# One program from routing to the end, and a buffer for every tile in the last stage, in a hybrid decoder step

**Profile.** How to read it: one execution, slowest core, us unless ns; L and a number is a source line. 1 busy time by engine, 2 the same in 40 slices (tenths; PEclk the granted TensorE clock), 3 DMA queues, 4 the chain that set the end, 5 groups by cost and what they waited for, 6 DMA issues and landing times. The chain is left out here.

```text
span 1465.4 us, 24091 instructions
## 1 busy us (share of the span) xinstructions
PE 1268.1 (87%) x9162; PEld 894.7 (61%) x9162; DVE 633.4 (43%) x1518; ACT 372.8 (25%) x748; POOL 111.2 (8%) x272
## 2 busy tenths in 40 slices
PE   0899998989999899988787886999995299999976
PEld 0566785767678788655364553555553188888842
DVE  0401314445354646366866764467336212121117
ACT  3401200121212224244545552222212011111113
POOL 0500000000000001020000000000000111111022
PEclk9999998999999999999898988999997599999999
DMA  7521101010020106667786969999840679999746
GB/s 207 205 111 51 58 29 43 30 31 30 0 88 1 60 3 215 229 249 260 287 299 237 318 231 380 334 355 348 299 152 19 208 250 304 297 304 299 251 174 231
DMA packets 163717, 274.02 MB, mean 187 GB/s; under 512 B 19041, under 2 KB 78178, under 8 KB 163618
## 3 DMA queue, kind: packets, MB, share of 16 engines
q1 hardware_dynamic: 141072, 221.90, 44.6%
q0 software_dynamic: 11104, 38.28, 7.3%
q10 hardware_dynamic: 11442, 12.51, 2.7%
HBM read 235.55 MB, written 37.09 MB: 186 GB/s over the span
## 5 line engine op out<-in xcount | busy, mean ns | idle before, releaser
L973 PE MATMUL bank<-arena 128*128 128x352 f32 x768 | 237.6, 468 | 0.0
L973 PEld LDWEIGHTS bank<-arena 128*128 128x128 f32 x768 | 146.8, 194 | 80.2 <-issue 5.2
L976 PE MATMUL bank<-arena 128*128 128x256 f32 (+1 forms) x864 | 195.2, 383 | 0.6 <-issue 0.6
L976 PEld LDWEIGHTS bank<-arena 128*128 128x128 f32 (+1 forms) x864 | 155.0, 182 | 33.0 <-issue 5.7
L1546 DVE STREAM_TRANSPOSE arena<-arena 128x512 f32<-128x512 f32 x256 | 156.2, 677 | 21.4 <-DMA arena<-in_cache_k_dram 21.0
L1962 PEld LDWEIGHTS bank<-arena 128*128 128x128 f32 x1024 | 142.6, 192 | 9.2 <-issue 9.2
L1962 PE MATMUL bank<-arena 128*128 128x160 f32 x1024 | 143.7, 302 | 1.9 <-DVE arena L2047 1.9
L1250 PE MATMUL bank<-arena 128*128 128x512 f32 x256 | 119.7, 611 | 7.5 <-DMA arena<-in_w_out_dram 7.5
L1095 PE MATMUL bank<-arena,tab 128*32 128x256 f32 x1024 | 71.3, 426 | 19.8 <-ACT arena L779 13.1
L1250 PEld LDWEIGHTS bank<-arena 128*128 128x128 f32 x256 | 46.9, 193 | 60.8 <-issue 53.0
L719 ACT ACTIVATE arena<-bank 128x352 f32<-128x352 f32 x48 | 22.2, 463 | 224.5 <-PE bank L973 224.5
(11 more groups left out here) (306 smaller groups left out, 1474.6 us busy)
## 6 DMA issues: line engine op xcount, KB each, us to landing
arena<-in_cache_k_dram SPq DMA_DIRECT2D x256, 256.0 KB, 4.7
arena<-in_cache_v_dram SPq DMA_DIRECT2D x256, 256.0 KB, 3.9
arena<-in_expert_w_dram SPq DMA_DIRECT2D x48, 1024.0 KB, 8.6
arena<-in_w_in_dram SPq DMA_DIRECT2D x14, 1024.0 KB, 5.1
expert_scratch<-route POOLq DMA_DIRECT2D x40, 256.0 KB, 5.6
expert_scratch<-arena ACTq DMA_DIRECT2D x16, 512.0 KB
out_dram<-arena SPq DMA_DIRECT2D x12, 512.0 KB, 2.9
arena<-in_x_prompt_dram SPq DMA_DIRECT2D x4, 1024.0 KB, 10.9
```

The source lines that it names most:

```text
L973: mm = nc.tensor.matmul(bank(g)[:, 0:N3], w[:, k, c * P:(c + 1) * P], hT[:, k * TOK + n * N3:k * TOK + (n + 1) * N3], start=(k == 0), stop ...
L976: mm = nc.tensor.matmul(bank(g)[0:ROWS[c], 0:256], tok(hT, k, c), w[:, k, :], start=(k == 0), stop=(k == KC - 1))
```

**Old kernel.**

| what | before |
|---|---|
| time, median of 3 runs | 1472.09 us (1469.22 to 1472.66) |
| profiled execution, its own time | 1467.2 us |
| profiled execution, span | 1465.4 us |
| PE busy | 1268.1 us, 87% of the span |
| DVE busy | 633.4 us, 43% |
| ACT busy | 372.8 us, 25% |
| POOL busy | 111.2 us, 8% |

**Computes.**

```python
def hier_moe(h, wg, bg, we, be, w1, w3, w2):
    ...
    gate = p_top * jax.nn.softmax(top_l, axis=-1)
    expert_id = g_idx * EXPERTS_PER_GROUP + e_idx
    combine = jnp.sum(jax.nn.one_hot(expert_id, N_EXPERTS, dtype=f32) * gate[..., None], axis=1)
    y = jnp.zeros(t.shape, f32)
    for e in range(N_EXPERTS):
        he = jax.nn.silu(t @ w1[e]) * (t @ w3[e])
        y = y + combine[:, e:e + 1] * (he @ w2[e])
    return y.astype(h.dtype).reshape(shp)
...
        x = x + mixed @ w_out[l]
        x = x + hier_moe(rmsnorm(x, norm2_w[l]), ...)
...
    y_prompt = rmsnorm(xp, final_norm_w)
    y_sample = rmsnorm(xs, final_norm_w)
```

**Modification.** The barriers, the clearing of the semaphores and the second program go: each engine runs on from the routing into the experts, waiting on counts of a common semaphore (`routing`) for what it needs. The drain and the wait of all engines ahead of the last stage go as well; GpSimd waits for the stores to the scratch alone. The last stage has nine buffers for either gathered row instead of rings of five, the second set over the expert weights' slots, and GpSimd issues all 18 gathers without a wait between them. TensorE adds the first four residuals ahead of the gathers. The scales are computed for two tiles at a time, and ScalarE's table for the square root is loaded by a dummy operation after the experts. Several semaphores of the earlier stages are merged without another order of the work; the moved bodies of the expert loop are unchanged and left out here.

```diff
-        YBUF = 5
-        ya = [take(D, T0 + i * D) for i in range(YBUF)]
-        yb = [take(D, T0 + (YBUF + i) * D) for i in range(YBUF)]
-        fw = take(D, T0 + 2 * YBUF * D)
+        ya = [take(D, T0 + i * D) for i in range(TILES)]
+        yb = [take(D, C0 + i * D) for i in range(TILES)]
+        fw = take(D, T0 + TILES * D)
...
-        def phase_end(eng, k):
-
-            eng.drain().then_inc(sem("phase"), 1)
-            eng.wait_ge(sem("phase"), 5 * k)
...
+        ROUTING = {"group": 1, "pair": 2, "counts": 3, "slots": 4, "experts": 6, "ids": 7, "gates": 8}
+
+        GATHERED = [("knat_out0", 48), ("knat_out1", 32), ("knat_out2", 32), ("knat_out3", 32), ("zeros_out", 32 * (2 * PAIRS - SURE) * TR // P)] + [(f"yg{i}", 0) for i in range(5, TILES)]
+
+        block = ctx.enter_context(nc.Block())
...
+            turns = sp.value_load(more_i[0:1, 0:1], min_val=1, max_val=PAIRS - 1)
+            with sp.Fori(0, turns) as t:
...
+            for i in range(TILES):
+                sp.wait_ge(sem("xh_ready"), TILES + i + 1)
+                dst = ys_v if i == TILES - 1 else yp_v[:, i, :]
+                sp.dma_start(dst, ya[i][0:ROWS[i], :]).then_inc(sem("state_out"), 16)
+            sp.wait_ge(sem("state_out"), 16 * (H + TILES))
...
+            pool.wait_ge(sem("routing"), ROUTING["ids"])
+            def gather(t, s):
+                n = t * 2 + s
...
+            gather(0, 0)
+            gather(0, 1)
+            turns = pool.value_load(more_i[0:1, 0:1], min_val=1, max_val=PAIRS - 1)
+            with pool.Fori(0, turns) as t:
+                for s in range(2):
+                    pool.wait_ge(sem("xgT_ps"), t * 2 + s + 1)
+                    gather(t + 1, s)
+            pool.wait_ge(sem("ye_out0"), turns * 32 + 64)
+            pool.wait_ge(sem("ye_out1"), turns * 32 + 64)
+            pool.sem_inc(sem("seen"), 1)
+            for i in range(TILES):
+                for c, buf in enumerate((ya, yb)):
+                    pool.indirect_dma_start(out=buf[i][0:ROWS[i], :], out_offset=None, in_=ye_d,
+                                            in_offset=bass.IndirectOffsetOnAxis(ap=slot_i[0:ROWS[i], c * TILES + i:c * TILES + i + 1], axis=0)).then_inc(sem(GATHERED[i][0]), 16)
...
+            act.wait_ge(sem("routing"), ROUTING["experts"])
+            turns = act.value_load(more_i[0:1, 0:1], min_val=1, max_val=PAIRS - 1)
...
+            nit = turns + 1
+            with act.Fori(0, nit) as t:
+                for s in range(2):
+                    silu(t, s)
+                    results(t, s)
+            act.wait_ge(sem("ye_out0"), nit * 32 + 32)
+            act.wait_ge(sem("ye_out1"), nit * 32 + 32)
+            act.dma_start(fw, final_norm_w.rearrange("(a n) -> a n", a=1).broadcast_to([P, D])).then_inc(sem("vecs"), 16)
+            nc.scalar.activation(att[:, 0:1], epsc, ACT.Sqrt)
+            for i in range(TILES):
+                r = ROWS[i]
+                act.wait_ge(sem("x1_ready"), 20 + i + 1)
+                nc.scalar.activation(yb[i][0:r, :], ya[i][0:r, :], ACT.Square, accum_out=ss[0:r, i:i + 1]).then_inc(sem("ss1"), 1)
+                if i % 2 or i == TILES - 1:
+                    j = i - i % 2
+                    act.wait_ge(sem("ss1"), TILES + i + 1)
+                    nc.scalar.activation(rstd[0:r, j:i + 1], ss[0:r, j:i + 1], ACT.Sqrt, scale=1.0 / D, bias=epsc[0:r, :]).then_inc(sem("rms1"), 1)
...
+            pe.wait_ge(sem("routing"), ROUTING["experts"])
+            pe.sem_inc(sem("ye_ps"), 6)
+            pe.sem_inc(sem("h_ps"), 2)
+            turns = pe.value_load(more_i[0:1, 0:1], min_val=1, max_val=PAIRS - 1)
...
+            flip_rows(0, 0)
+            with pe.Fori(0, turns) as t:
+                pair(t, True)
+            pair(turns, False)
+            def residual(i):
+                r = ROWS[i]
+                for n in range(2):
+                    nc.tensor.matmul(ps[2 * (i % 4) + n][0:r, :], ident[0:r, 0:r], x1[i][0:r, n * 512:(n + 1) * 512], start=True, stop=False)
+
+            pe.wait_ge(sem("xT_s"), turns * 6 + 9)
+            residual(0)
+            pe.wait_ge(sem("ye_a"), turns * 4 + 6)
+            pe.wait_ge(sem("ye_v"), turns * 2 + 3)
+            residual(1)
+            residual(2)
+            residual(3)
+            for i in range(TILES):
+                r = ROWS[i]
+                if i == 0:
+                    pe.wait_ge(sem("routing_act"), 3 + TILES)
+                pe.wait_ge(sem(GATHERED[i][0]), GATHERED[i][1] + 32)
+                for n in range(2):
+                    mm = nc.tensor.matmul(ps[2 * (i % 4) + n][0:r, :], diag2[0:r, i * P:i * P + r], yb[i][0:r, n * 512:(n + 1) * 512], start=False, stop=True)
+                mm.then_inc(sem("x1_ps"), 1)
+                if i + 4 < TILES:
+                    pe.wait_ge(sem("x1_ready"), 20 + i + 1)
+                    residual(i + 4)
...
-        block_a.__exit__(None, None, None)
-
-        KEPT = ("wexp0", "wexp1", "wthr0", "wthr1", "wdown0", "wdown1")
-        nc.all_engine_barrier()
-        nc.clear_and_free_semaphores([v for k, v in sems.items() if k not in KEPT])
-        for name in [k for k in sems if k not in KEPT]:
-            del sems[name]
-        part[0] = "_b"
-        nc.all_engine_barrier()
-
-        block = ctx.enter_context(nc.Block())
...
-            phase_end(sp, 1)
-            for i in range(TILES):
-                sp.wait_ge(sem("y_ready"), i + 1)
-                dst = ys_v if i == TILES - 1 else yp_v[:, i, :]
-                sp.dma_start(dst, ya[i % YBUF][0:ROWS[i], :]).then_inc(sem(f"y_out{i % YBUF}"), 16)
-            for i in range(YBUF):
-                sp.wait_ge(sem(f"y_out{i}"), 16 * len(range(i, TILES, YBUF)))
...
-            phase_end(pool, 1)
-
-            for i in range(TILES):
-                if i >= YBUF:
-                    pool.wait_ge(sem("ssf"), i - YBUF + 1)
-                    pool.wait_ge(sem(f"y_out{i % YBUF}"), 16 * (i // YBUF))
-                for c, buf in enumerate((ya, yb)):
-                    pool.indirect_dma_start(out=buf[i % YBUF][0:ROWS[i], :], out_offset=None, in_=ye_d,
-                                            in_offset=bass.IndirectOffsetOnAxis(ap=slot_i[0:ROWS[i], c * TILES + i:c * TILES + i + 1], axis=0)).then_inc(sem(f"yg{c}{i % YBUF}"), 16)
...
-            phase_end(act, 1)
-            act.dma_start(fw, final_norm_w.rearrange("(a n) -> a n", a=1).broadcast_to([P, D])).then_inc(sem("fw"), 16)
-            for i in range(TILES):
-                r = ROWS[i]
-                act.wait_ge(sem("x2_ready"), i + 1)
-                nc.scalar.activation(yb[i % YBUF][0:r, :], ya[i % YBUF][0:r, :], ACT.Square,
-                                     accum_out=ss[0:r, i:i + 1]).then_inc(sem("ssf"), 1)
-                act.wait_ge(sem("ssf"), i + 1)
-                nc.scalar.activation(rstd[0:r, i:i + 1], ss[0:r, i:i + 1], ACT.Sqrt, scale=1.0 / D, bias=epsc[0:r, :]).then_inc(sem("rmsf"), 1)
...
-            phase_end(pe, 1)
-
-            for i in range(TILES):
-                r = ROWS[i]
-                if i >= 4:
-                    pe.wait_ge(sem("x2_ready"), i - 3)
-                for n in range(2):
-                    nc.tensor.matmul(ps[2 * (i % 4) + n][0:r, :], ident[0:r, 0:r], x1[i][0:r, n * 512:(n + 1) * 512], start=True, stop=False)
-                pe.wait_ge(sem(f"yg1{i % YBUF}"), 16 * (i // YBUF + 1))
-                for n in range(2):
-                    mm = nc.tensor.matmul(ps[2 * (i % 4) + n][0:r, :], diag2[0:r, i * P:i * P + r], yb[i % YBUF][0:r, n * 512:(n + 1) * 512], start=False, stop=True)
-                mm.then_inc(sem("mixed"), 1)
...
-            phase_end(dve, 1)
-
-
-            dve.wait_ge(sem("fw"), 16)
-
-            ch2 = Chain(dve, sem("dve_last"))
-
             def combine(i):
                 r = ROWS[i]
-                dve.wait_ge(sem(f"yg0{i % YBUF}"), 16 * (i // YBUF + 1))
-                dve.wait_ge(sem("mixed"), i + 1)
-                a_ = ya[i % YBUF][0:r, :]
+                dve.wait_ge(sem("x1_ps"), 17 + i + 1)
                 for n in range(2):
-                    last = V.scalar_tensor_tensor(out=a_[:, n * 512:(n + 1) * 512], in0=a_[:, n * 512:(n + 1) * 512], scalar=gate1[0:r, i:i + 1],
+                    last = V.scalar_tensor_tensor(out=ya[i][0:r, n * 512:(n + 1) * 512], in0=ya[i][0:r, n * 512:(n + 1) * 512], scalar=gate1[0:r, i:i + 1],
                                                   in1=ps[2 * (i % 4) + n][0:r, :], op0=ALU.mult, op1=ALU.add)
-                last.then_inc(sem("x2_ready"), 1)
-
+                last.then_inc(sem("x1_ready"), 1)
+
+            def scales(i):
+                r, j = ROWS[i], i - i % 2
+                dve.wait_ge(sem("rms1"), TILES + j // 2 + 1)
+                ch.step(mean_eps(ss[0:r, j:i + 1], D))
+                inverse(rstd[0:r, j:i + 1], ss[0:r, j:i + 1])
+
+            def result(i):
+                r = ROWS[i]
```

(188 more changed lines are left out.)

93 lines of the change are left out of this document (7 added, 86 removed).

**Outcome.** New time over old: 0.9946, so faster.

| what | before | after |
|---|---|---|
| time, median of 13 runs each | 1470.39 us (1464.51 to 1477.19) | 1462.32 us (1459.55 to 1466.63) |
| ratio to before, 95% interval | | 0.9946 (0.9933 to 0.9959) |
| profiled execution, its own time | 1467.2 us | 1460.45 us |
| profiled execution, span | 1465.4 us | 1458.6 us |
| PE busy | 1268.1 us | 1269.8 us |

The kernel became 8 us faster, not the 19 us forecast. The two spans were cut at four points that both traces have: the last index cast of the routing, VectorE's last copy of an expert result, the first combine of the last stage, and the end.

The account below looks back on a forecast made before the run. Where the change acts, two waits were taken as the bound, not TensorE: one ahead of the experts, one in the last stage. 1472.1 - 11 - 8 = 1453 us, range 1447 to 1460.

Parts of the forecast that it names:

- The middle, 11 us: Between routing and experts: GpSimd's first index copy starts at about 1144.9 instead of 1156.45 us; 11.5 us go, 11 taken.
- The expert weights, loaded at the same time: At the experts' start: weights load beside the gather, as they did before; 11 us taken where 11.5 go from the path.
- The last stage, 8 us saved: From first combine to end: 37.6 us falls to 28.2, saving 9.4; 8 us taken because last tiles may land late.
- The step that failed: Last stage: with a buffer per tile, VectorE's own work remains, 24.2 us plus 4 us for scales, 28.2 us.
- The buffers: Last stage: with a buffer for each tile, GpSimd's 17.1 us of waiting for stores to free buffers goes.
- Late tiles by shared DMA engines: Last stage: all gathers in one go share DMA engines with stores; last tiles may land some microseconds late.
- A clock that recovers late: Experts: TensorE's clock, at half in the gap, recovers late; six slots lose 42 us, giving 1495 us; slower given chance 0.02.

**Why the prediction was wrong.**

The direction was right and the size was not: 1453 us was forecast, with 1447 to 1460, and 1462.32 was measured. The forecast had two terms, 11 us saved where the two programs meet and 8 us in the last stage.

*The middle, 11 us: right.* The forecast said that without the barriers between the two programs GpSimd could go as soon as the indices are there, 11.5 us earlier. It did: its first index copy started 0.38 us behind the last index cast in place of 11.88. The stretch from the last index cast to the end of the experts fell by 12.2 us, and by 11.4 us in a kernel that has only the one program and keeps the old last stage (1460.53 us). The expert weights, loaded at the same time, did not take it back: TensorE's first transpose came 9.8 us behind GpSimd's first index copy, and 10.3 us before the change.

*The last stage, 8 us saved: wrong, 4.9 us lost.* The step that failed is the one that said that, once each tile has a buffer, VectorE's own work remains and sets the pace, 28.2 us for nine tiles. It counted VectorE's work and never walked TensorE's new order. In the changed kernel TensorE multiplies the second gathered rows of tile i by their gates, then waits for VectorE's combine of tile i, since the residual of tile i+4 goes into the same PSUM banks, and only then comes to the product of tile i+1, whose rows and banks are free. So VectorE's combine, TensorE's residual and TensorE's product stand in one chain, 1.41 + 1.98 + 1.73 and hand-overs = 5.19 us a tile for the first five tiles, where the kernel before took 3.43. **That order on TensorE is the main cause of the missing gain**: with the residual moved behind the next product, and nothing else changed, the last stage fell from 45.1 to 34.1 us and the kernel to 1452.99 us, 0.9875 of before. Doubling the residual instead made the kernel 9.6 us slower than the change, as work on the critical path must.

The Trainium skill has the rule in "TensorE: Matmul & The Clock Gate", section "Step-by-step: what each phase is for": only weight loads are pulled ahead, and "The MATMULs themselves stay in program order". The traces agree: in the changed kernel the product of tile 1 started 9.3 us after the gather of its rows was issued (1407.65 to 1416.95), behind the waiting residual, while with the residual moved behind it the same product had ended 8.7 us after the issue (1401.40 to 1410.09).

*The buffers: right in kind.* It was forecast that GpSimd's 17.1 us of waiting for stores would go, and it went. The kernel before with nine buffers and nothing else took 1463.98 us, 0.9942 of its time, and its last stage 35.7 us in place of 40.2. In the changed kernel with the residual moved the last stage takes 34.1 us, a saving of 6 us where 8 were forecast: TensorE's two products of 1.72 us each then set the pace for most tiles, which the sum of VectorE's work alone does not hold. That this kernel took 1452.99 us, the time that was forecast, is in part luck: 12 and 6 us were saved in place of 11 and 8.

*Late tiles by shared DMA engines: not the cause.* The forecast allowed some microseconds for gathers and stores that share the DMA engines. With all 18 gathers in one go and the residual moved, tiles came every 3.44 us while 398 GB/s moved.

*A clock that recovers late: small, and elsewhere.* The forecast's way to a slower time was a clock of TensorE that stays low in the experts. It did not show: the granted clock was at 1.00 within 10 us of the first transpose, by 1176 us before and by 1166 us after. In the last stage it fell to 0.53 for 3.6 us after TensorE's pauses, and one product took 1.8 us longer. With the residual moved TensorE had no pauses from the first combine on, and the clock stayed in full.

The account, in us: -12.2 in the middle; -1.2 up to the first combine, which belongs to the one execution, as four further kernels, two of them with the same opening of the last stage, took 15.1 to 15.5 us there, and before took 15.2; +4.9 in the last stage: +8.2 up to the combine of tile 5 (27.73 against 19.54 us from that of tile 0), of which some 1.8 are the clock, and -3.3 after it. Of the latter the buffers make 2.1, as the kernel before with nine buffers took 18.5 us there and without them 20.6; the rest was not taken apart.

**What to carry to other kernels.**

When a change frees one engine, walk the order of every engine that feeds it, one instruction at a time: an instruction that waits for the consumer of the last tile, put ahead of the ready work of the next tile, chains the engines, and buffers for every tile cannot undo that. Put the refill of a freed buffer or bank behind the next tile's product, so that its wait runs beside work. A barrier costs what its last engine does before it reaches it: here, as read from the traces, SyncE's issue of weights, some 9 of 11.5 us.

**What the runs showed of the hardware.**

The part of the kernel ahead of the routing's last cast is the same work in all kernels here, but took 1139.50 to 1150.46 us in six profiled executions. A gain of a few us is therefore better read from stretches that both traces have than from two spans.

In the changed kernel TensorE's granted clock fell from 1.00 to 0.53 for 3.6 us. Ahead of that TensorE had been busy for 7.40 of 11.70 us, with a pause of 1.5 us in each turn, and its last work was a residual of 32 rows. With each of the five residuals doubled it was busier, for 16.25 of 21.0 us and then 5.42 of 8.0, with the same pauses, and the clock fell as well, to 0.62 from 1448 to 1454 us, while it worked on the 32-row residual. With the residual moved behind the next product TensorE was busy throughout, and the clock stayed at 1.00, the 32-row residual included. Whether the pauses alone do it, or the 32 rows have a part, these runs do not separate.
